# Second attention: first unit finished ahead of the last queries, one copy ahead of the last exponents

## What was changed

GpSimd's loop over the units becomes a function `fold_b`, called for unit 0 ahead of query part 5. VectorE calls `probs_b(0)` ahead of `scores_b(1)`. TensorE runs `turn_b(0)` ahead of all of the sample's scores, not in their middle. ScalarE copies the turned scores of unit 8 ahead of the exponents of unit 10, and computes one square root of a constant behind the last unit.

```diff
 # GpSimd
-            adds = 0
-            for i, (kind, j) in enumerate(UNITS):
+            adds = [0]
+
+            def fold_b(i):
+                kind, j = UNITS[i]
                 rows, cols, kept, b0, x = scored(i)
                 x = x[0:rows]
                 pool.wait_ge(S["b_exp"], i + 1)
...
+            for i in range(6):
+                if i == 5:
+                    fold_b(0)
+                pre(first["qB"] + 2 * i)
+                pre(first["qB"] + 2 * i + 1)
...
+            for i in range(1, len(UNITS)):
+                fold_b(i)
 # ScalarE
             for i in range(len(UNITS) + 2):
-                if 1 <= i < len(UNITS) and i not in (SAMPLE, SAMPLE + 1):
+                if 1 <= i < len(UNITS) - 1 and i not in (SAMPLE, SAMPLE + 1):
                     exp_b(i)
                 if i == len(UNITS) + 1:
                     outputs_b()
                 if i >= 2:
                     turned_b(i - 2)
+                if i == len(UNITS) - 1:
+                    exp_b(i)
...
+            nc.scalar.activation(MIN[:, 0:1], EPSB[:], ACT.Sqrt)
             act.wait_ge(S["b_pv"], len(UNITS))
 # VectorE
+            probs_b(0)
             for i in range(1, len(UNITS) + 1):
                 if i < len(UNITS) and i != SAMPLE:
                     scores_b(i)
...
-                if i:
+                if i > 1:
                     probs_b(i - 1)
 # TensorE, in the sample's branch of scores_b and in the loop over the units
-                    between()
...
-            def first_turn():
-                wait_user(pe, ("qB", 4))
-                turn_b(0)
-
             for i in range(len(UNITS) + 3):
                 if 1 <= i < len(UNITS) and i != SAMPLE + 1:
-                    scores_b(i, first_turn)
+                    if i == SAMPLE:
+                        wait_user(pe, ("qB", 4))
+                        turn_b(0)
+                    scores_b(i)
```

More of the change, by code:

```diff
@@ L774, in _, with add @@
             nc.gpsimd.memset(QSB[:], 0.0).then_inc(S["zb"], 1)
+            def add(x, a, b, n):
+                nc.gpsimd.tensor_tensor(x[:, a:a + n], x[:, a:a + n], x[:, b:b + n], ALU.add).then_inc(S["b_add"], 1)
+            adds = [0]
+            def fold_b(i):
+                kind, j = UNITS[i]
+                rows, cols, kept, b0, x = scored(i)
+                x = x[0:rows]
+                pool.wait_ge(S["b_exp"], i + 1)
+                if kind == "s":
+                    new = R16 + R4 + R1
+                    todo = ((256, R16, 256), (new, new + NEWT, NEWT), (448, R16 + R4, 64), (960, R16 + R4 + 64, 64), (new, new + 2 * NEWT, NEWT))
+                elif kind == "w":
+                    todo = ((256, 512, 256),)
+                else:
+                    todo = ((512, 768, 256), (0, 640, P))
+                for a, b, n in todo:
+                    if adds[0]:
+                        pool.wait_ge(S["b_add"], adds[0])
+                    add(x, a, b, n)
+                    adds[0] += 1
             for i in range(6):
+                if i == 5:
+                    fold_b(0)
                 pre(first["qB"] + 2 * i)
@@ L801, in _ @@
                 ins.then_inc(S["t2"], 1)
-            def add(x, a, b, n):
-                nc.gpsimd.tensor_tensor(x[:, a:a + n], x[:, a:a + n], x[:, b:b + n], ALU.add).then_inc(S["b_add"], 1)
-            adds = 0
-            for i, (kind, j) in enumerate(UNITS):
[L809 to L823, removed]
+            for i in range(1, len(UNITS)):
+                fold_b(i)
             for i in range(4):
@@ L2006, in dense_b, with scores_b @@
                 ins.then_inc(S["slab"], 1)
-            def scores_b(i, between=None):
+            def scores_b(i):
                 kind, j = UNITS[i]
```

## The computation

```python
qp = (hp @ w_q_b[b]).reshape(bp, tp, B_N_GROUPS, B_SLOTS, HEAD_DIM)
op = dilated_prompt(qp, kbp, vbp, slopes_b)      # per group: softmax(q k * scale - slope * dist)
osm = dilated_sample(qs, kcb, vcb, slopes_b)     # the same against cache + new rows
# combine_groups: the groups' outputs weighted by softmax over their log-sum-exps,
# which is one softmax over the keys of all three groups
xp = xp + op.reshape(bp, tp, B_SLOTS * HEAD_DIM) @ w_o_b[b]
xp = xp + swiglu(rms_norm(xp, g_ffn[l]), w_gate_up[l], w_down[l])
```

## The kernel as it stood

| | |
|---|---|
| time, median of 3 runs | 1040.09 us (1039.36 to 1096.88) |
| profiled execution | 1047.0 us, span of its slowest core 1045.2 us |
| spans, cores 0 to 3 | 1038.1, 1032.4, 1032.4, 1032.2 us |
| spans, cores 4 to 7 | 1037.6, 1042.5, 1045.0, 1045.2 us |
| granted clock, median of each die | 0.988 and 0.972 |
| busy shares, core 7 | PE 96%, DVE 60%, ACT 44%, POOL 21% |
| chain that ended last | PE 81%, DVE 8%, ACT 4%, issue 3%, POOL 2% |

### Profiler output for the unedited kernel

One profiled execution on the slowest core, in us unless ns is written; L12 is line 12 of the kernel. 1 busy time (PEld: TensorE's weight loads), 2 busy tenths in 40 slices (PEclk: granted clock), 3 DMA queues, 4 the chain that ended last, 5 costly groups with the idle time before them and its releaser, 6 DMA issues.

```text
span 1045.2 us, 17429 instructions; the slowest of 8 cores (1032.2 to 1045.2 us)
## 1 busy us (share of the span) xinstructions
PE 1002.4 (96%) x7035; PEld 958.2 (92%) x7035; DVE 628.6 (60%) x964; ACT 457.8 (44%) x776; POOL 221.4 (21%) x198
## 2 busy tenths in 40 slices
PE   5999999999999999999999999999999898899996
PEld 5897887789999999999999999999999587899996
DVE  6376676754596863477643777444336524778763
ACT  7434545443434541155421454334226334766651
POOL 0033233201211000000000000024208422365572
PEclk9899999999989899999999999999899997899998
DMA  6710010112254522122232222224937201588760
GB/s 193 217 52 21 21 42 21 41 42 81 71 124 117 140 82 81 44 89 101 81 84 69 81 82 77 89 79 137 286 135 250 61 1 61 174 239 252 236 208 27
DMA packets 33761, 112.17 MB, mean 107 GB/s; under 512 B 4450, under 2 KB 5986, under 8 KB 33394
## 3 DMA queue, kind: packets, MB, share of 16 engines
q1 hardware_dynamic: 33298, 108.13, 34.5%
q0 software_dynamic: 384, 2.93, 0.8%
HBM read 107.42 MB, written 8.03 MB: 110 GB/s over the span
## 4 chain that ended last, share of the span: by engine, by line
PE 81%; DVE 8%; ACT 4%; issue 3%; POOL 2%; DMA 0%; DVEq 0%; SPq 0%; ACTq 0%; POOLq 0%
PE PS L1736 38%; PE PS L1916 22%; PE PS L1990 10%; PE PS L1991 5%; DVE SA L1344 3%; ACT SA L957 3%; DVE SA L1337 1%; POOL QB L800 1%; PE PS L2047 1%; ACT WH L866 1%; PE PS L2105 1%; PE PS L2069 1%; DVE PTA L1358 1%; PE PS L2051 1%; PE PS L2052 1%
## 5 line engine op out<-in xcount | busy, mean ns | idle before, releaser
L588 DVE TENSOR_TENSOR WL<-RAW,WH 128x1024 fp32r<-128x1024 f32 (+1 forms) x129 | 167.0, 1298 | 80.5 <-ACT WH L866 80.0
L866 ACT CAST WH<-RAW 128x1024 fp32r<-128x1024 f32 (+1 forms) x142 | 145.5, 1026 | 150.3 <-PE PS L1736 90.3
L1736 PE MATMUL PS<-XH,WH 128*128 128x324 f32 (+1 forms) x448 | 107.3, 322 | 11.3 <-DVE XL L1263 11.3
L1736 PE MATMUL PS<-XL,WH 128*128 128x324 f32 (+1 forms) x448 | 104.9, 317 | 0.0
L1736 PE MATMUL PS<-XH,WL 128*128 128x324 f32 (+1 forms) x448 | 104.7, 317 | 0.0
L1736 PEld LDWEIGHTS PS<-XH,WH 128*128 128x128 f32 x448 | 78.4, 200 | 19.7 <-issue 18.3
L1427 DVE TENSOR_TENSOR X<-PS,X 128x648 f32<-128x648 f32 x32 | 26.6, 833 | 92.2 <-PE PS L1736 92.2
L698 POOL COPY SQS<-SQ 128x648 f32<-128x648 f32 x2 | 1.5, 728 | 376.0 <-ACT SQ L889 376.0
L1736 PE MATMUL PS<-HH,WL 128*128 128x324 f32 x352 | 80.8, 311 | 0.0
L1736 PE MATMUL PS<-HL,WH 128*128 128x324 f32 x352 | 80.8, 311 | 0.0
L1736 PE MATMUL PS<-HH,WH 128*128 128x324 f32 x352 | 80.7, 310 | 0.0
(11 more groups left out here) (269 smaller groups left out, 2376.7 us busy)
## 6 DMA issues: line engine op xcount, KB each, us to landing
RAW<-in_w_gu SPq DMA_DIRECT2D x88, 512.0 KB, 4.5
RAW<-in_w_dn SPq DMA_DIRECT2D x32, 448.0 KB, 4.3
RAW<-in_w_dn SPq DMA_DIRECT2D x16, 512.0 KB, 4.6
RAW<-in_w_qB SPq DMA_DIRECT2D x12, 512.0 KB, 6.8
RAW<-in_w_qA SPq DMA_DIRECT2D x8, 512.0 KB, 4.5
RAW<-in_w_oA SPq DMA_DIRECT2D x8, 512.0 KB, 3.5
X<-in_xq SPq DMA_DIRECT2D x8, 324.0 KB, 8.8
XLOW<-in_xlow SPq DMA_DIRECT2D x8, 256.0 KB, 7.5
```

The costliest lines, as they stand in the source:

```text
L588: engine.tensor_tensor(lo, source(item), hi.bitcast(F32), ALU.subtract).then_inc(S[sem], 1)
L866: nc.scalar.copy(split(item)[0], source(item)).then_inc(S["wh"], 1)
L1736: ins = mm(PS[:, b + c, 0:width], w[:, k * P:(k + 1) * P], x[:, k, a:a + width], start=(k == 0 and n == 0), stop=(k == nk - 1 and n == 2))
```

## A guess before measuring

It took TensorE's order and waits to bound the second attention; 3.0 (first unit) + 1.4 (copy) + 0.6 (square root) = 5.0 us, from 1040.1 to about 1035.1 us, range 1029.5 to 1039.3 us.

## Timing with the edit

The edit saved 1.0% of the run time.

Over 13 runs each, the median went from 1040.53 us to 1030.51 us. The ratio of after to before is 0.9899 with a 95% interval from 0.988 to 0.9919. By that ratio the kernel takes 10.5 us less, a little over 1%, where the prediction had 5.0 us.

The account below looks back on a forecast made before the run.

Parts of the forecast that it names:

- The first unit's wait: Second attention: GpSimd folds unit 0 in idle time, TensorE's 2.3 us wait goes, its turn moves into a gap; 3.0 us.
- The copy ahead of the last exponents: Last units: ScalarE copies turned scores before the last unit's exponents, cutting TensorE's 2.2 us wait by about 1.4 us.
- The early square root: At 888.87 us: the 1.28 us table load moves into idle time, half already hidden under the last sums; 0.6 us.
- The clock: Granted clock blurs the time: a low-clock stretch moved by the new order is worth up to 5.7 us either way.
- The slower outcome: Slowest core's attention: the new order lays a low-clock stretch there, eating the 5.0 us and ending near 1041 us.

Follow-up runs that it names:

- the end of the change alone: The copy ahead of the last exponents and the early square root put into the kernel before, first unit unchanged: 1040.46 us, ratio 0.9968 (0.9936 to 1.0).

## Afterwards

### Why the prediction was right in its direction and forecast half of the gain

The 10.5 us have two causes of about equal size: the new order takes away about 4.8 us in which TensorE waited, and since it no longer waits so long there, its clock more often stays at 2.4 GHz where it fell to 1.2 GHz before. The mean span of the cores over all compared runs fell from 1034.3 to 1024.3 us, 10.0 us; less 4.8 us of waits (3.05, 1.13 and 0.62) leaves 5.2 us. The clock itself agrees: the time lost to the lower clock, estimated as a core's span times one minus its granted clock, fell from 12.7 to 7.1 us, by 5.6 us.

- **The first unit's wait: foreseen 3.0 us, measured 3.0 us.** The prediction said that GpSimd could fold the first unit in the idle time before the last query part and that TensorE's 2.3 us wait, ahead of the first unit's turn (its transpose), would go. The wait went from 2.32 to 0.20 us and the turn moved into the gap ahead of the sample's scores. The fold took 1.27 us, where the prediction had read 1.9 us out of a longer group, and GpSimd still waited 1.32 us after it. From the second unit's scores to the third part of the sample's scores TensorE took 12.83 us before (core 2, 802.76 to 815.59 us) and 9.78 us after (core 3, 799.18 to 808.96 us), both at full clock: 3.05 us less.
- **The copy ahead of the last exponents: foreseen 1.4 us, measured 1.1 us.** The wait that TensorE has at the last units for ScalarE's copy of turned scores, called the second wait below, went from 2.20 to 1.07 us. It did not end with the copy, as the prediction took it, but with VectorE, which scales the unit before last only behind the tables of the last.
- **The early square root: foreseen 0.6 us, measured 0.6 us.** With the table load moved ahead, TensorE's idle time before the first product behind the next norm went from 3.56 to 2.94 us.
- **The clock: foreseen as a blur of up to 5.7 us either way, with nothing in the sum; measured as a gain of about 5.2 us.** This is the step that failed. The sum of 5.0 us held the waits alone, though the timelines of before already showed what stood behind them: on core 1 twenty matmuls behind the 2.2 us wait took 2.40 us, and the clock there was at 0.50. With matmuls that nobody reads in both waits and the order as before, the kernel became faster by itself (ratio 0.9974, 0.9953 to 0.9996) and lost 3.0 us less to the clock. With the first unit early it took 1035.01 us, and 1031.28 us when the second wait was filled with such matmuls as well; the stretch at 1.2 GHz at the last units then showed on 1 core of 8 in place of 8.
- **The slower outcome** that the prediction named, a long stretch at low clock laid over the slowest core by the new order, did not come. Such stretches did not vanish either: with the reordered end and the early square root alone one core took 1037.8 us, the others 1027.4 to 1032.1 us. But the slowest core lay about 5 us above the mean of the cores both before (1039.5 against 1034.3 us) and after (1028.9 against 1024.3 us).

The range, 1029.5 to 1039.3 us, held the 1030.51 us only because it had been widened for the clock either way; that the clock went the good way was not foreseen, and in that the prediction was lucky.

What stays open: at the sample the clock does not follow from the one 2.3 us wait. With that wait alone filled, no core fell right behind it, but 4 of 8 did behind the next wait, of 0.78 us, and the ratio, 0.9985 (0.9967 to 1.0002), cannot be told from no change. After the change 2 of 8 cores still fell behind that short wait; the runs do not show why some do and others do not. Nor do they show why the clock also fell on one to three cores of every profile ahead of the second wait, with TensorE busy, and stayed low there for some 3 us and more (core 3 after the change: from 834 to 849 us).

### What to carry to other kernels

In a stage where TensorE sets the time but waits for other engines every few us, price a wait with the matmuls behind it: compare the duration of the same instruction in a stretch with and without a wait ahead of it (2.40 against 1.31 us here), and add the difference to the wait. To learn whether the clock or the wait is the cost, fill the wait with matmuls whose results nobody reads and look at the granted clock. Where one core of eight sets the time, look at the mean over all cores and runs as well: with the reordered end and the early square root alone it fell by 3.6 us, where the ratio of the slowest core's time was 0.9968 (0.9936 to 1.0).

### What the runs showed of the hardware

- Behind a wait of 2.20 us at the last units the clock fell on 21 of the 22 cores that came to it at 2.4 GHz (the kernel before, the first unit early alone, the first wait filled). The twenty matmuls behind it then took 2.20 to 2.40 us; on the one core that held its clock, core 4 of before, on the slowed die, 1.31 us.
- At the same place no core fell behind a wait of 1.07 us (15 cores: the whole change, the end of the change alone), and none where the wait was worked through with extra matmuls (15 cores). The twenty matmuls took 1.31 us.
- Matmuls without a use made a kernel a little faster: a ratio of 0.9974 (0.9953 to 0.9996) with both waits filled.
- The switch of ScalarE's table took 1.28 us, at 852 us after the change, where nothing waited for it, as at 889 us before, just ahead of the norm. The Trainium skill gives about 1283 ns for the load itself ("ScalarE: Activation LUTs", section "What ACT_TABLE_LOAD costs"), and the trace agrees. Ahead of the norm only 0.6 us of it counted: on core 7 of before the load began at 888.87 us, while TensorE ran the last of the sums until 889.50 us.
